# Waits for single chunks of the turned tokens in front of two products of a transformer's second block

### What does this kernel compute?

```python
def second_block(x, norm_mix_pre, norm_mix_post, norm_ffn_pre, norm_ffn_post, w_up, w_down,
              attn_w_qkv, attn_w_o, mlstm_w_in, mlstm_b_gates, mlstm_norm_h, mlstm_w_out):
    h = x
    for layer in range(DEPTH):
        j = layer // N_MIXERS
        u = rms_norm_2(h, norm_mix_pre[layer])
        if layer % N_MIXERS == 0:
            u = moba_attention(u, attn_w_qkv[j], attn_w_o[j])   # q, k, v = split(u @ w_qkv)
        ...
        h = h + rms_norm_2(u, norm_mix_post[layer])
        u = squared_relu_mlp(rms_norm_2(h, norm_ffn_pre[layer]), w_up[layer], w_down[layer])
        h = h + rms_norm_2(u, norm_ffn_post[layer])
    return h
```

### What was edited?

The semaphore that counts split weights of the second block also counts three low parts of the turned tokens behind v0.0 (chunks 0 to 2 of pT00) and three behind f0 (chunks 0 to 2 of half 1, eT10). `turned_lows` raises it after each of them. v0.0's first token half waits for one chunk at a time; its second half stands in a call of its own, which waits for pT10. f0 waits for the whole of fT00 and then for one chunk at a time of half 1.

```diff
-    split2 = Count(nc, "second_split", order2)
+    chunks_after = {"v0.0": "pT00", "f0": "eT10"}
+    split2 = Count(nc, "second_split", [n for u in order2
+                                        for n in [u] + [f"{chunks_after[u]}.{c}" for c in range(3) if u in chunks_after]])
...
@@ features (new argument chunk_ready=None)
+            if chunk_ready and n == 0 and k < HALF:
+                PE.wait_ge(*chunk_ready[k])
             last = three(bank[:, n * S:(n + 1) * S], [t[:, k, n * P:(n + 1) * P] for t in w],
...
@@ turned_lows (new argument chunk_low=None)
-            DVE.wait_ge(*t_high.at(f"{count_tag or tag}{h}{c4}"))
+            name = f"{count_tag or tag}{h}{c4}"
+            DVE.wait_ge(*t_high.at(name))
             for c in range(4):
...
+                if chunk_low and c4 == 0 and c < 3:
+                    last.then_inc(*chunk_low.inc(f"{name}.{c}"))
             last.then_inc(*plan.inc(f"{tag}{h}{c4}"))
...
@@ second_tensor
-        for half in range(2):
-            r(f"v0.{half}", xT2, [["v0.0"], ["v0.1"]], 4 * half, 4, half == 1,
-              [bank2.freed(f"pT{h}{half}") for h in range(NH)])
+        v0 = [["v0.0"], ["v0.1"]]
+        PE.wait_ge(*split2.at("v0.0"))
+        r("v0.0", xT2, v0, 0, 4, False, halves=(0,),
+          row_ready=[split2.at(f"pT00.{c}") for c in range(3)] + [bank2.freed("pT00")])
+        r("v0.0", xT2, v0, 0, 4, False, [None, bank2.freed("pT10")], halves=(1,))
+        r("v0.1", xT2, v0, 4, 4, True, [bank2.freed(f"pT{h}1") for h in range(NH)])
...
         for i in range(NF):
-            f(f"f{i}", xT2, (("fT00", "fT10"), ("fT01", "fT11")) if i == 0 else ())
+            if i == 0:
+                f("f0", xT2, (("fT00",), ("fT01", "fT11")),
+                  [split2.at(f"eT10.{c}") for c in range(3)] + [bank2.freed("fT10")])
+            else:
+                f(f"f{i}", xT2)
...
@@ second_vector
-                turned_lows(bank2, "pT", h, xT2, G_PRE2, groups=(c4,))
+                turned_lows(bank2, "pT", h, xT2, G_PRE2, None, (c4,),
+                            split2 if (h, c4) == (0, 0) else None)
...
-                turned_lows(bank2, "fT", h, xT2, G_FFN2, "eT", groups=(c4,))
+                turned_lows(bank2, "fT", h, xT2, G_FFN2, "eT", (c4,),
+                            split2 if (h, c4) == (1, 0) else None)
```

More of the change, by code:

```diff
@@ L454, in three, with features @@
         return PE.matmul(o, ll, rh, start=False, stop=stop, skip_group_check=True)
-    def features(u, plan, split, unit, parts, buffer, x, ready=(), pairs=slice(0, 2 * KC)):
+    def features(u, plan, split, unit, parts, buffer, x, ready=(), pairs=slice(0, 2 * KC), chunk_ready=None):
         PE.wait_ge(*split.at(u))
@@ L546, in take_low, with turned_lows @@
         DVE.tensor_tensor(p[1][:, :], lanes[n % len(lanes)], p[0][:, :].bitcast(F32), ALU.subtract).then_inc(*split.inc(u))
-    def turned_lows(plan, tag, h, dst, gain, count_tag=None, groups=(0, 1)):
+    def turned_lows(plan, tag, h, dst, gain, count_tag=None, groups=(0, 1), chunk_low=None):
         high, low = dst
         for c4 in groups:
-            DVE.wait_ge(*t_high.at(f"{count_tag or tag}{h}{c4}"))
+            name = f"{count_tag or tag}{h}{c4}"
+            DVE.wait_ge(*t_high.at(name))
             for c in range(4):
@@ L2111, in second_tensor, with f, r @@
     def second_tensor():
-        def f(u, x, ready=()):
-            features(u, bank2, split2, unit2, parts2, buffer2, x, ready)
-        def r(u, x, into, first_row, n_rows, closing, ready=None, halves=(0, 1), closed=None):
+        def f(u, x, ready=(), chunk_ready=None):
+            features(u, bank2, split2, unit2, parts2, buffer2, x, ready, chunk_ready=chunk_ready)
+        def r(u, x, into, first_row, n_rows, closing, ready=None, halves=(0, 1), closed=None, row_ready=None):
             rows(u, bank2, split2, unit2, early2, parts2, buffer2, x, into, first_row, n_rows, closing, ready, halves,
-                 closed=closed)
+                 row_ready, closed)
         def out_rows(tag, x, unit, of, halves=(0, 1)):
```

### What does the profiler show before the change?

How to read it: one execution, slowest core, us unless ns; L and a number is a source line. 1 busy time by engine, 2 the same in 40 slices (tenths; PEclk the granted TensorE clock), 3 DMA queues, 4 the chain that set the end, 5 groups by cost and what they waited for, 6 DMA issues and landing times.

```text
span 973.9 us, 12897 instructions
## 1 busy us (share of the span) xinstructions
PE 935.9 (96%) x5259; PEld 634.8 (65%) x5259; DVE 443.4 (46%) x761; ACT 351.3 (36%) x568; POOL 25.9 (3%) x40
## 2 busy tenths in 40 slices
PE   7999999998999999999999999887999989999997
PEld 6979889884444443444434443334999889998886
DVE  5887665535232322322222322214676656655444
ACT  6745564532221121221211221115554455454332
POOL 1310000000000000000000000000000000000000
PEclk9999999999999999999999999999999999999999
DMA  9954453479999999999999999999944635555501
GB/s 317 360 190 173 167 173 130 176 272 413 407 427 429 428 425 427 428 429 428 427 428 425 429 429 427 427 427 376 328 158 146 204 117 178 173 180 204 178 1 43
DMA packets 72638, 289.81 MB, mean 298 GB/s; under 512 B 5121, under 2 KB 44673, under 8 KB 59650
## 3 DMA queue, kind: packets, MB, share of 16 engines
q1 hardware_dynamic: 72002, 288.79, 76.0%
q10 hardware_dynamic: 576, 0.17, 0.1%
HBM read 287.90 MB, written 1.05 MB: 297 GB/s over the span
## 4 chain that ended last, share of the span: by engine, by line
PE 83%; DMA 9%; ACT 3%; DVE 3%; issue 2%; POOL 0%; DVEq 0%; ACTq 0%
PE bank L1589 19%; PE bank L452 14%; PE bank L453 14%; PE bank L454 14%; PE bank L1611 10%; DMA ring<-in_w_gate_up_second 4%; DMA ring<-in_attn_w_qkv 4%; PE bank L1561 3%; PE bank L1627 3%; ACT w_high L514 1%; PE bank L745 1%; PE bank L783 1%; PE bank L504 1%; PE bank L1600 1%; PE bank L1579 1%
## 5 line engine op out<-in xcount | busy, mean ns | idle before, releaser
L546 DVE TENSOR_TENSOR w_low<-ring,w_high 128x2048 fp32r<-128x2048 f32 x76 | 174.0, 2289 | 110.9 <-ACT w_high L514 110.8
L1589 PE MATMUL bank<-ring,arena 128*64 128x512 f32 x928 | 207.1, 595 | 6.6 <-DMA ring<-in_w_gate_up_second 5.3
L514 ACT ACTIVATE w_high<-ring 128x2048 fp32r<-128x2048 f32 x76 | 145.5, 1915 | 140.4 <-PE bank L454 138.2
L1589 PEld LDWEIGHTS bank<-ring,arena 128*64 128x64 f32 x928 | 64.9, 137 | 134.0 <-issue 117.2
L452 PE MATMUL bank<-xT_high,w_high 128*128 128x256 f32 x384 | 110.2, 287 | 1.8 <-DVE xT_low L555 1.8
L1726 DVE SCALAR_TENSOR_TENSOR y_low<-bank,arena,y_high 64x512 fp32r<-64x512 f32 x64 | 48.0, 750 | 138.0 <-ACT y_high L1661 137.6
L1611 PE MATMUL bank<-ring,arena 128*64 128x512 f32 x464 | 106.0, 598 | 4.4 <-issue 4.4
L454 PE MATMUL bank<-xT_high,w_low 128*128 128x256 f32 x384 | 109.4, 285 | 0.0
L453 PE MATMUL bank<-xT_low,w_high 128*128 128x256 f32 x384 | 109.3, 285 | 0.0
L1661 ACT ACTIVATE y_high<-bank,arena 64x512 fp32r<-64x512 f32 x64 | 43.7, 682 | 125.8 <-PE bank L1611 125.3
L1648 ACT ACTIVATE arena<-bank 128x256 f32<-128x256 f32 x32 | 12.3, 385 | 191.1 <-PE bank L1589 191.1
(11 more groups left out here) (296 smaller groups left out, 1499.1 us busy)
## 6 DMA issues: line engine op xcount, KB each, us to landing
ring<-in_w_down SPq DMA_DIRECT2D x28, 2048.0 KB, 27.9
ring<-in_w_gate_up_first SPq DMA_DIRECT2D x27, 2048.0 KB, 24.5
ring<-in_w_gate_up_second SPq DMA_DIRECT2D x27, 2048.0 KB, 25.9
ring<-in_w_down SPq DMA_DIRECT2D x18, 1024.0 KB, 4.9
ring<-in_w_up SPq DMA_DIRECT2D x16, 1024.0 KB, 5.3
ring<-in_attn_w_qkv SPq DMA_DIRECT2D x12, 1024.0 KB, 12.9
ring<-in_w_in SPq DMA_DIRECT2D x10, 1024.0 KB, 11.6
ring<-in_w_kv_mem SPq DMA_DIRECT2D x8, 1024.0 KB, 5.9
```

The lines of the kernel that those rows point to most:

```text
L514: SC.activation(parts[buffer[0][u]][0][:, :], lanes[n % len(lanes)], ACT.Copy).then_inc(*high.inc(u))
L546: DVE.tensor_tensor(p[1][:, :], lanes[n % len(lanes)], p[0][:, :].bitcast(F32), ALU.subtract).then_inc(*split.inc(u))
L1589: last = PE.matmul(GU[t * SLOTS:(t + 1) * SLOTS, 0:NGU], xs[:, k, :], wgu[:, :, c, t * (DE // JT):(t + 1) * (DE // JT)], start=k == 0, sto ...
```

### How fast was the old version?

| | us |
|---|---|
| median of 3 runs | 976.66 |
| the three runs | 973.96, 976.66, 976.76 |
| the profiled execution, its own time | 975.14 |
| its span | 973.9 |
| TensorE matmul busy | 935.9 (96%) |
| VectorE busy | 443.4 (46%) |
| ScalarE busy | 351.3 (36%) |
| granted TensorE clock, mean | 0.996 |

### What was expected?

TensorE was taken to bound the second block; the waits summed to 0.8 + 0.8 - 0.1 = 1.5 us, or 3.2 without the clock's fall. Likeliest was 976.7 - 1.9 = 974.8 us, range 972.6 to 976.9.

### What happened to the run time?

Run time stayed within half a per cent, down by 0.44%.

| | before | after |
|---|---|---|
| median of six runs each, us | 975.59 | 971.38 |
| lowest, highest | 973.7, 976.96 | 970.85, 974.39 |
| ratio of after to before, 95% interval | | 0.9956 (0.994 to 0.9972) |
| the profiled execution: its time, its span | 975.14, 973.9 | 973.21, 971.9 |
| TensorE busy, granted clock | 935.9, 0.996 | 934.8, 0.997 |

The changed kernel was faster by 4.2 us (0.4%). The two profiled executions are only 2.0 us apart.

The account below looks back on a forecast made before the run.

Parts of the forecast that it names:

- The waits: At the first products of the second block and of the FFN, starting after one low part gains 0.8 us each.
- The 0.1 us given back: In the FFN, TensorE catches up with VectorE's twelve low parts after 24 products, losing at most 0.1 us.
- The clock behind the FFN's first product: The earlier start may prevent TensorE's fall to half clock there, worth 1.7 us; 4 chances in 10.
- its two branches: Behind the FFN's first product: fall to half clock stays, gain 1.5 us; fall gone, gain 3.2 us, 4 chances in 10.

### Why the prediction missed on the low side

**The waits: right in size.** Letting a product start after one low part of four should bring 0.8 us at each of two places. Where the clock did not fall, the stretch from the last scatter of the experts to the second block's first product took 5.82 and 5.81 us with the old wait and 5.04 to 5.05 with the new one, and from there to the FFN's first product it took 108.90 to 108.91 with the old wait and 108.11 to 108.22 with the new one. That is 0.77 and about 0.78 us, 1.55 in sum, and with the new wait at one place alone only that stretch was shorter. This is the main cause that the runs show for a faster kernel: TensorE bounds the second block practically without a gap, so both starts reach the end. One detail was read wrongly without harm: at the second block's first product a chunk feeds one group of three products before the next chunk is wanted, not two. The group lasts 0.68 us there and 0.36 us in the FFN, and a low part 0.27 us, so no new wait opened.

**The 0.1 us given back: not there.** The prediction let TensorE catch up with VectorE after 24 products in the FFN, though its own figures had VectorE done at 789.33 us, ahead of TensorE at 789.4. In the execution with the new wait in the FFN alone and full clock the low parts ended at 789.45, the 24 products at 789.71, and the products ran on 0.12 us apart.

**The clock behind the FFN's first product: open, and priced too high.** The prediction reasoned that 0.8 us less idle time might keep TensorE's clock from falling to half (1.2 GHz) there, with 4 chances in 10, for 1.7 us. In its two profiled executions the changed kernel had that fall once, and once not, so neither branch is confirmed. With matmuls of ones, without effect on the result, in TensorE's waits, the granted clock was 1.00 in the second block up to TensorE's last product in both profiled executions; that took 2.1 us off the kernel before and 1.7 us off the changed one, which points to most of the cost of the falls being still in the changed kernel (both figures are known only to some 2 us). From the FFN's first product to the end it took 184.9 to 185.0 us without a fall, 186.5 with 3.4 us of products at half clock and 186.3 with 3.0 us: 1.3 to 1.5 us, not 1.7. The products start 0.12 us apart at full clock and 0.21 at half, which is less than a factor of two. The gain of 1.9 us follows from no sum of the prediction: its two branches, 1.5 and 3.2 us at 6 and 4 chances in 10, make 2.2.

**The step that failed: everything ahead of the second block was taken as fixed, and the base from three runs.** The forecast took 1.9 us off the median of three runs, 976.7, and gave a range that ended at 972.6. The base was too high: the kernel before measured 975.59 in six runs, 975.87 in 35 and 975.89 in 17. That alone does not explain the miss: from 975.59 the same 1.9 us lead to 973.7, and the range, moved along, ends at 971.5, still above the 971.38 measured. The sum's only term for the clock was the fall behind the FFN's first product. The runs show that falls come at other places too, in a number that changes from one execution of a program to the next: one and four in the two profiled executions of the changed kernel. The mean granted clock of a run shows how much of it they took. Five of the six runs that gave 971.38 us had 0.997; of twelve further runs of the same kernel five did, and their median was 973.63 us, inside the range. The six had a mean of 0.9963, the twelve of 0.9948, the 52 further runs of the kernel before of 0.9946. A fall of 3.4 us at half clock lowers this mean by 0.0017 and costs 1.3 to 1.5 us, so (an estimate) some 1.2 us of the 1.5 between the means of the six and of the twelve are falls that the six happened to be spared. That the gain of the six came out at 4.2 us was in good part luck; the twelve gave 2.3 us (3.0 by the ratio, interval 1.6 to 4.4).

Falls are not all that differs ahead of the change. Up to the experts' last scatter the seven profiled executions took between 671.35 and 674.85 us. Five of them ran their first products at half pace, 0.43 instead of 0.23 us apart, which made their experts begin over 1 us later, and the waits for the experts' weights out of memory add up to between 5.0 and 6.3 us.

**What stays open.** The two waits are 1.55 us, and both intervals of the whole kernel lie above that or end at it (2.7 to 5.9 us from the six runs, 1.6 to 4.4 from the twelve). Against it, with matmuls in the waits of both kernels and hardly a fall the difference is 1.5 us, and the two halves of the change sum to 1.5. At a mean granted clock of 0.997 four runs of the kernel before have a median of 974.1 us and ten of the changed one 971.6, so the mean clock alone does not account for the rest. The change may be worth up to a microsecond or so beyond its waits, and no run here isolates that. That shorter idle times make falls somewhat rarer is not shown.

### What carries over to other kernels?

Where the engine that bounds a stage waits for several pieces of which it can use one at a time, and each piece lasts it longer than the next takes to come (0.68 us of products at the second block's first product against 0.27 us for a low part), signal after the first piece: the gain is the time of the pieces no longer waited for, and it can be read from one timeline. For a gain of a microsecond and a half in a thousand, take the base from many runs, and cut the traces at the same instructions: the stretches without a fall gave each effect to about 0.1 us where twelve whole runs left it open by 2.8 us. Filling a bounding TensorE's waits with idle matmuls that end before the wait does is worth a try of its own; here it took 2.1 us off the kernel before (ratio 0.9977, interval 0.9959 to 0.9994). And look at the mean granted clock of every run before you believe a small gain: six runs with fewer falls than usual made 2.3 us look like 4.2.

### What was seen of the hardware?

- At the FFN's first product (f0) the clock fell to half although TensorE was idle there for no longer than 1.83 us at a time: in the kernel before, idle for 1.57 and 1.82 us within 5 us, it fell 1.4 us after the product behind the second wait had begun. The changed kernel has 1.57 and 1.05 us there; the clock fell in one of its executions, in the second of these waits, and not in the other, nor with the wait at f0 alone changed. The pattern of work did not decide it alone. The Trainium skill, "TensorE: Matmul & The Clock Gate", Part 1 (The HAM clock gate), says that the stretches over which the chip judges activity run free and do not start anew with a kernel; by that rule the same program can be slowed at other places from one execution to the next, and the traces agree: one fall on record, at f0, in one execution of the changed kernel, and four in another, none of them at f0.
- In the execution with the new waits at the second block's first product alone the half clock lasted for 5.29 us of work behind f0 and was there before the first product; the stretch to the end was then 187.49 us, 2.5 over the undisturbed 185.0.
- The granted clock of the profile can miss a slow start. In four executions it is 1.00 while the first products with 512 columns stand 0.43 us apart, the pace for which a fifth has 0.50 on record (11.03 to 14.40 us); at full pace it is 0.23. The distance of products shows it where the clock does not.
